# The first projection's leading groups taken without the norm's factor, and its input rewritten behind them through PSUM

**Trace summary.** How to read it: one execution, slowest core, us unless ns; L and a number is a source line. 1 busy time by engine, 2 the same in 40 slices (tenths; PEclk the granted TensorE clock), 3 DMA queues, 4 the chain that set the end, 5 groups by cost and what they waited for, 6 DMA issues and landing times.

```text
span 2295.4 us, 27675 instructions
## 1 busy us (share of the span) xinstructions
PE 2233.8 (97%) x11176; PEld 1834.7 (80%) x11176; DVE 899.7 (39%) x1574; ACT 897.9 (39%) x1488; POOL 908.9 (40%) x387
## 2 busy tenths in 40 slices
PE   7999779999999999999999999999999999999998
PEld 6789677778888888888888888767888888888887
DVE  5375434544564540136332114361644223233201
ACT  4544544554454442244223223463426433322311
POOL 3321242224544454456444444124443444444442
PEclk9999989999999999999999999999999999999999
DMA  4200231114233333232333333113331223333331
GB/s 157 83 28 29 78 127 56 49 49 133 83 91 97 98 111 101 74 92 83 101 101 92 110 92 99 45 41 107 93 92 39 91 92 101 92 94 104 96 101 46
DMA packets 54991, 197.95 MB, mean 86 GB/s; under 512 B 6352, under 2 KB 7248, under 8 KB 54480
## 3 DMA queue, kind: packets, MB, share of 16 engines
q1 hardware_dynamic: 52416, 188.77, 26.8%
q10 hardware_dynamic: 2448, 7.41, 0.9%
HBM read 194.06 MB, written 2.10 MB: 85 GB/s over the span
## 4 chain that ended last, share of the span: by engine, by line
PE 90%; DVE 5%; POOL 2%; ACT 2%; issue 1%; DMA 1%; ACTq 0%; DVEq 0%; SPq 0%
PE dense L738 15%; PE dense L740 15%; PE dense L739 15%; PE misc L738 5%; PE misc L740 5%; PE misc L739 5%; PE misc L679 3%; PE misc L681 2%; PE misc L680 2%; POOL h L630 2%; PE dense L718 1%; PE dense L722 1%; PE dense L721 1%; PE dense L679 1%; PE dense L680 1%; PE dense L681 1%
## 5 line engine op out<-in xcount | busy, mean ns | idle before, releaser
L642 POOL TENSOR_TENSOR w_lo<-raw,w_hi 128x1024 fp32r<-128x1024 f32 x349 | 857.9, 2470 | 1241.6 <-ACT w_hi L1297 1186.0
L1297 ACT ACTIVATE w_hi<-raw 128x1024 fp32r<-128x1024 f32 x352 | 361.8, 1050 | 158.8 <-PE dense L740 87.5
L738 PE MATMUL dense<-u_hi,w_hi 128*128 128x512 f32 x872 | 343.5, 394 | 2.1 <-DVE slot L1960 1.1
L740 PE MATMUL dense<-u_hi,w_lo 128*128 128x512 f32 x872 | 339.4, 389 | 0.0
L739 PE MATMUL dense<-u_lo,w_hi 128*128 128x512 f32 x848 | 330.1, 389 | 0.0
L738 PE MATMUL dense<-a_hi,w_hi 128*128 128x512 f32 x528 | 205.4, 389 | 0.0
L739 PE MATMUL dense<-a_lo,w_hi 128*128 128x512 f32 x528 | 205.4, 389 | 0.0
L740 PE MATMUL dense<-a_hi,w_lo 128*128 128x512 f32 x528 | 205.4, 389 | 0.0
L738 PEld LDWEIGHTS dense<-u_hi,w_hi 128*128 128x128 f32 x872 | 163.7, 188 | 38.9 <-issue 3.8
L740 PEld LDWEIGHTS dense<-u_hi,w_lo 128*128 128x128 f32 x872 | 163.7, 188 | 34.1
L739 PEld LDWEIGHTS dense<-u_lo,w_hi 128*128 128x128 f32 x848 | 159.2, 188 | 35.3 <-issue 2.4
(11 more groups left out here) (450 smaller groups left out, 3985.1 us busy)
## 6 DMA issues: line engine op xcount, KB each, us to landing
raw<-in_weights SPq DMA_DIRECT2D x352, 512.0 KB, 3.6
h<-in_x SPq DMA_DIRECT2D x4, 512.0 KB, 6.1
alibi<-in_alibi ACTq DMA_DIRECT2D x1, 2048.0 KB, 7.4
h<-in_x ACTq DMA_DIRECT2D x2, 1024.0 KB, 6.8
out<-result SPq DMA_DIRECT2D x8, 256.0 KB, 2.2
masks_in<-in_masks ACTq DMA_DIRECT2D x1, 512.0 KB, 9.1
p_raw<-in_p ACTq DMA_DIRECT2D x1, 512.0 KB, 3.5
mvb<-in_mvb ACTq DMA_DIRECT2D x1, 512.0 KB, 3.1
```

Source lines behind the costliest of these rows:

```text
L642: nc.gpsimd.tensor_tensor(w_lo[:, s % SPLITS, :, :], raw[:, s % RAWS, :, :], w_hi[:, s % SPLITS, :, :].bitcast(F32), ALU.subtract).then_in ...
L738: mm(out, hi, src_hi[:, i, :], start=(i == 0), stop=False)
L740: last = mm(out, lo, src_hi[:, i, :], start=False, stop=(i == k - 1))
L1297: f(w_hi[:, s % SPLITS, :, :], raw[:, s % RAWS, :, :], ACT.Copy).then_inc(w_part, 1)
```

**Starting point.**

- time, median of 3 runs (lowest to highest): 2301.77 us (2300.68 to 2304.97)
- profiled execution: 2297.24 us, span 2295.4 us
- TensorE busy: 2233.8 us, 97% of the span
- VectorE, ScalarE, GpSimd busy: 899.7, 897.9, 908.9 us (39%, 39%, 40%)
- mean granted TensorE clock: 0.991 of full speed
- chain that ended last: TensorE 90%, VectorE 5%, GpSimd 2%, ScalarE 2%, issue 1%, DMA 1%
- input transfers (512 KB), issue to landing: 6.1 us in the median of four
- weight slabs (512 KB), issue to landing: 3.6 us in the median
- load of an activation table on ScalarE: 1.28 us

**Computes.**

```python
def rmsnorm(x, w):
    y = x * lax.rsqrt(jnp.mean(x * x, axis=-1, keepdims=True) + EPS)
    return y * w

u = rmsnorm(x, norm_mix_pre)                       # 512 x 1024
(qa, ka, va, za, ba, aa, qb, ...) = jnp.split(u @ w_in, offs, axis=-1)
qkv = jax.nn.silu(causal_dwconv(jnp.concatenate([qa, ka, va], -1), conv_w))
q, k, v = jnp.split(qkv, 3, axis=-1)
q = l2norm(q) * dk ** -0.5                         # per head of 128
k = l2norm(k)
...                                                # the rest of both blocks is untouched
```

**Patch.** The first projection's four leading groups take `x` times the gain, without the norm's factor, as soon as a chunk has landed. The factor's sums are made on TensorE inside these groups, ahead of chunks 6 and 7 of the first of them. VectorE then copies the factor to SBUF (`r_first`), rewrites all eight chunks of `u` with the factor for the groups behind (the scaled chunk passes through two PSUM banks instead of SBUF slots), and multiplies the outputs of the first four groups by the factor, one ahead of each convolution. The leading matmuls on constants and the wait for the whole norm ahead of the projection are gone. The vector table and the first four weight slabs are loaded in turn with the input on one queue; identity, ones and the masks are loaded later. The outputs of `qkv` rotate over five PSUM banks instead of four.

```diff
         @block.sync
-            for i in range(4):
-                sp.dma_start(h[:, 2 * i:2 * i + 2, :], t["x"][...]).then_inc(x_loaded[i], 16)
-            for s in range(NSLABS):
-                if s >= RAWS:
-                    sp.wait_ge(*split_of(s - RAWS))
+            sp.dma_start(vec[:, 0:NVEC], t["vec"]).then_inc(x_loaded[0], 16)
+            for s in range(4):
+                sp.dma_start(raw[:, s, :, :], t["weights"][s]).then_inc(w_loaded[s], 16)
+                sp.dma_start(h[:, 2 * s:2 * s + 2, :], t["x"][...]).then_inc(x_loaded[s], 16)
+            sp.dma_start(ident[:, :], t["ident"]).then_inc(in_loaded, 16)
+            sp.dma_start(ones[:, :], t["ones"]).then_inc(in_loaded, 16)
+            for s in range(RAWS, NSLABS):
+                sp.wait_ge(*split_of(s - RAWS))
...
         @block.tensor
-            pe.wait_ge(in_loaded, 48)
-            norm_row("pre0", busy=(16, 2, 12))
-            dense("qkv", u_hi, u_lo, (u_ready, 0), length_sum)
+            dense("qkv", u_hi, u_lo, (u_ready, 0), length_sum, row="pre0", row_at=((0, 6), (0, 7)), again=DC, dst=misc[2])
...
         @block.scalar
+            def early_act():
+                f(spare_col, one_col, ACT.Sqrt)
+                for c in range(DC):
+                    act.wait_ge(x_loaded[c // 2], 16 if c >= 2 else 32)
+                    f(u_hi[:, c, :], h[:, c, :], ACT.Copy, scale=V("mix_pre", c)).then_inc(u_part, 1)
+                    if c % 2 == 0:
+                        feed_to(c // 2 + 1)
+                    square("pre0", c, h[:, c, :])
+                root("pre0", misc[2])
...
-            act.dma_start(vec[:, 0:NVEC], t["vec"]).then_inc(in_loaded, 16)
-            act.dma_start(ident[:, :], t["ident"]).then_inc(in_loaded, 16)
-            act.dma_start(ones[:, :], t["ones"]).then_inc(in_loaded, 16)
+            act.wait_ge(pool_step, 3)
+            act.wait_ge(x_loaded[0], 32)
+            early_act()
             act.dma_start(masks_in[:, :, :], t["masks"]).then_inc(c_loaded, 16)
             act.dma_start(rowmask[:, :], t["rowmask"]).then_inc(c_loaded, 16)
-            act.wait_ge(pool_step, 3)
-            norm_act(0, 0)
-            split_hi(0, "qkv")
+            rewrite_hi(0, "qkv", misc)
             for c in range(13):
                 if c < 12:
                     after_group("qkv", c)
+                    if c < 4:
+                        act.wait_ge(qs_done, c + 1)
...
         @block.vector
-            for c in range(1, DC):
-                add_squares("pre0", c)
-            norm_apply(0, "mix_pre", (0, 0))
+            dve.wait_ge(x_loaded[0], 32)
+            for c in range(DC):
+                late_lo(c, "mix_pre", 0)
+                if c >= 1:
+                    add_squares("pre0", c)
+            late_inverse("pre0", r_first, misc[2])
+            rewrite("mix_pre", DC, misc[2], misc)
+            dve.wait_ge(in_loaded, 32)
             TT(pair_of[:, 0:8], ident[:, 0:8], ident[:, 32:40], ALU.add)
             TT(pair_of[:, 8:12], ident[:, 64:68], ident[:, 96:100], ALU.add)
+            def first_scaled(c):
+                dve.wait_ge(dense_done, group_of("qkv", c))
+                out = out_bank("qkv", c)
+                TT(out[:, :], out[:, :], r_first[:, :], ALU.mult).then_inc(qs_done, 1)
+            first_scaled(0)
             for c in range(12):
+                if c + 1 < 4:
+                    first_scaled(c + 1)
                 dve.wait_ge(cv_lin, c + 1)
                 ...                                   # the three operations of the convolution
```

More of the change, by code:

```diff
@@ L242, in build @@
         r_sb = arena("r_sb", 86, [S])
+        r_first = arena("r_first", 24, [S])
         p_raw = at("p_raw", 88 * KB, [2, S])
@@ L315, in build @@
         u_read = sem("u_read")
+        qs_done = sem("qs_done")
         po_copy = sem("po_copy")
@@ L381, in build @@
         hid_done = sem("hid_done")
-        kvc_done = sem("kvc_done")
         kvc_copied = sem("kvc_copied")
@@ L558, in build @@
             bank_of[START[f"proj_m{m}"][1]] = 6 + m % 2
+        for c in range(12):
+            bank_of[START["qkv"][1] + c] = (0, 1, 2, 3, 7)[c % 5]
         for c in range(2):
@@ L602, in _ @@
         def _(sp):
-            for i in range(4):
-                sp.dma_start(h[:, 2 * i:2 * i + 2, :], t["x"][:, 2 * i:2 * i + 2, :]).then_inc(x_loaded[i], 16)
-            for s in range(NSLABS):
-                if s >= RAWS:
-                    sp.wait_ge(*split_of(s - RAWS))
+            sp.dma_start(vec[:, 0:NVEC], t["vec"]).then_inc(x_loaded[0], 16)
+            for s in range(4):
+                sp.dma_start(raw[:, s, :, :], t["weights"][s]).then_inc(w_loaded[s], 16)
+                sp.dma_start(h[:, 2 * s:2 * s + 2, :], t["x"][:, 2 * s:2 * s + 2, :]).then_inc(x_loaded[s], 16)
+            sp.dma_start(ident[:, :], t["ident"]).then_inc(in_loaded, 16)
+            sp.dma_start(ones[:, :], t["ones"]).then_inc(in_loaded, 16)
+            for s in range(RAWS, NSLABS):
+                sp.wait_ge(*split_of(s - RAWS))
                 sp.dma_start(raw[:, s % RAWS, :, :], t["weights"][s]).then_inc(w_loaded[s % RAWS], 16)
@@ L686, in dense @@
             def dense(name, src_hi, src_lo, k_ready=None, after=None, row=None, row_at=((4, 0), (4, DC // 2)),
-                      again=None):
+                      again=None, dst=misc[3]):
                 def row_step(m, i):
                     if row and (m, i) == row_at[0]:
-                        row_sums(row, misc[3])
+                        row_sums(row, dst)
                     if row and (m, i) == row_at[1]:
-                        row_spread(row, misc[3])
+                        row_spread(row, dst)
                 tile, g0 = START[name]
@@ L766, in row_sums @@
             def row_sums(name, dst):
+                if name == "pre0":
+                    pe.wait_ge(in_loaded, 32)
                 r = NORMS.index(name)
@@ L1000, in compress @@
                                   start=(m == 0), stop=(m == 1))
-                last.then_inc(kvc_done, 1)
+                last.then_inc(hid_tr, 1)
             def nsa():
@@ L1242, in _ @@
             norm_row("post0", busy=(6, 2, 14))
-            dense("up", u_hi, u_lo, (u_ready, DC), row="pre1")
+            dense("up", u_hi, u_lo, (u_ready, 2 * DC), row="pre1")
             dense("down", a_hi, a_lo, (a_ready, 0))
@@ L1248, in _ @@
             dense("ple2", p_hi, p_lo)
-            dense("ple_gate_a", u_hi, ug_lo, (u_ready, 2 * DC))
+            dense("ple_gate_a", u_hi, ug_lo, (u_ready, 3 * DC))
             dense("ple3", p_hi, p_lo)
@@ L1257, in _ @@
             norm_row("post2", busy=(10, 2, 14))
-            dense("up1", u_hi, u_lo, (u_ready, 3 * DC), row="pre2")
+            dense("up1", u_hi, u_lo, (u_ready, 4 * DC), row="pre2")
             dense("down1", a_hi, a_lo, (a_ready, FC))
-            dense("wq", u_hi, u_lo, (u_ready, 4 * DC), row="pre3", row_at=((0, 2), (0, 3)), again=5 * DC)
+            dense("wq", u_hi, u_lo, (u_ready, 5 * DC), row="pre3", row_at=((0, 2), (0, 3)), again=6 * DC)
             dense("wk", u_hi, u_lo)
@@ L1279, in _ @@
             dense("out", mg_hi, mg_lo, (mg_ready, 0))
-            dense("up2", u_hi, u_lo, (u_ready, 6 * DC), row="pre4", row_at=((0, 2), (0, 3)))
+            dense("up2", u_hi, u_lo, (u_ready, 7 * DC), row="pre4", row_at=((0, 2), (0, 3)))
             dense("down2", a_hi, a_lo, (a_ready, 2 * FC))
@@ L1313, in norm_act, with rewrite_hi @@
                         feed(layer, c)
[L1314 to L1317, removed]
+                    act.wait_ge(h_ready, ready + c + 1)
                     square(f"pre{n}", c, h[:, c, :])
-                if n == 0:
-                    feed_to(1)
                 root(f"pre{n}")
-            def split_hi(k0, name):
-                feed_to((START[name][0] + 4 * DC - 1) // SLAB + 1)
+            def early_act():
+                f(spare_col, one_col, ACT.Sqrt)
                 for c in range(DC):
-                    act.wait_ge(ux_done, k0 + c + 1)
-                    f(u_hi[:, c, :], slot[4 + c % 2][:, :], ACT.Copy).then_inc(u_part, 1)
-            def rewrite_hi(k0, name):
+                    act.wait_ge(x_loaded[c // 2], 16 if c >= 2 else 32)
[4 more added lines that the diff above has]
+                root("pre0", misc[2])
+            def rewrite_hi(k0, name, scaled=slot[4:6]):
                 slabs = (START[name][0] + 4 * DC - 1) // SLAB + 1
@@ L1336, in rewrite_hi @@
                     if c < DC - 1:
-                        act.wait_ge(u_read, c + 1)
+                        act.wait_ge(u_read, (DC - 1) * k0 // DC + c + 1)
                     else:
                         act.wait_ge(dense_done, group_of(name, 3))
-                    f(u_hi[:, c, :], slot[4 + c % 2][:, :], ACT.Copy).then_inc(u_part, 1)
+                    f(u_hi[:, c, :], scaled[c % 2][:, :], ACT.Copy).then_inc(u_part, 1)
             def late_act(n, ready, gain, name, layer=None):
@@ L1434, in _ @@
                     if i == 0:
```

(39 more changed lines are left out.)

**Predicted.** TensorE was taken to bound this stretch in program order; group 5 beginning 6 us later plus 2 us of low clock made 8 us, so 2309 us, 8 times in 10 between 2302 and 2315 us.

**Effect.** The kernel needs nearly the same time, 0.33% more.

The changed kernel takes 2308.67 us (median of 13 runs, 2306.97 to 2315.14); the kernel before took 2301.47 us beside it (13 runs, 2297.06 to 2304.97). The ratio is 1.0033 with a 95% interval of 1.0024 to 1.0041: slower by about 7.6 us. The profiled execution took 2306.97 us with a span of 2305.1 us. TensorE is busy for 2232.6 us of it, against 2233.8 before, so the engine has no more to do; it is the waiting that grew.

What follows compares the result with a forecast made beforehand.

Steps and rivals of the forecast that it cites:

- the start: TensorE's first projection matmul: at about 11.5 us instead of 23.0, with the first slab and chunk landed near 6 us.
- The factor: Norm's factor in PSUM at about 36 us, ahead of the last chunk, with 2.7 us of unscaled TensorE work left.
- chunk 0: First chunk of the leading groups' projection matmuls on TensorE: about 3 us.
- The rewrite: VectorE rewrites u at 0.75 + 0.69 us a chunk, with the copy some 13 us; fifth group follows until about 49.5 us.
- The sums: First length sums want three VectorE convolutions, so group 5 begins 13 us behind the rewrite, at about 62.5 us.
- The clock: Idle TensorE comes back at clock 0.50, at the start or before group 5: another 2 us.
- 6 + 2 us: Group 5 begins 6 us later than before, plus 2 us for TensorE's low clock; the sum is 8 us.

**Why the prediction was right.**

**Outcome.** The forecast was a change for the worse by about 8 us, to 2309 us; measured were 2308.67 us, 7.6 us more than before by the ratio. The main cause is the one it named: the norm's factor comes late (38.2 us), VectorE then has the rewrite of the input and behind it the first convolutions to do in one line, and TensorE stands before length sums that need three of them. TensorE waits 2.7 us for that line in the fifth group and 6.3 us before the sums, and group 5 (the sixth, behind these sums) begins at 63.6 instead of 56.3 us. With the rewrite left out the kernel took 2300.9 us, level with the kernel before; with only the sums moved behind the next group it took 2302.39 us. Both remove the same wait, so these gains should not be added; no run did both.

The path was right. That the sum came out within 1 us is partly luck: single terms were off by 1 to 3 us, in both directions, as the next paragraphs show.

**The gain at the front is real, and smaller than the step that follows takes.** TensorE starts the projection 8.7 us earlier (14.3 instead of 23.0 us) but ends the four leading groups only 5.3 us earlier (40.9 instead of 46.2 us): the sums and the spread of the factor now lie inside them (0.94 and 1.05 us), and the first thirteen matmuls come 0.43 us apart instead of 0.23, which is 2.6 us; a wait of 0.8 us for the second chunk, which the kernel before had, is gone. The forecast had put the start at 11.5 us. That was 2.8 us too early, since it let the first chunk land near 6 us; issued at 1.65 us behind the vector table and the first weight slab, the chunk was first used at 8.67 us. The steps from there to the first matmul took 5.6 us, about the 5.5 us that the forecast gave them.

**The factor.** Forecast for 36 us, it stood at 38.2 us. The forecast added up the start (11.5 us), chunk 0 (3 us), the seven other chunks (19.4 us) and the factor's sums (2 us). This sum has a slip: the factor is spread ahead of the last chunk, so only six of the seven belong in it, and it should have come to 33.2 us. Against that the start came 2.8 us later and chunk 0 took 5.3 us (14.29 to 19.55), 2.3 us more, at the spacing of the lower clock. The 2.7 us of the last chunk, counted where they don't belong, hid about half of these two errors, which is luck.

**The rewrite.** Forecast at 13 us, it took 12.0 us, at 0.76 + 0.68 us a chunk on VectorE, as in the trace of the kernel before (0.75 + 0.69). The fifth group, 24 matmuls or 5.5 us at full pace, takes 9.9 us (41.15 to 51.09) because it follows the rewrite, which gives it a chunk every 1.4 us. Where the scaled chunks went through SBUF the rewrite took 16.0 us, as three subtractions with both inputs in SBUF were held by GpSimd's slab operations (about 2.08 us each instead of 0.68). This is the lock that the Trainium skill describes in "SBUF — State Buffer", in the section on terms: the port pair that both engines use is "held for the full instruction"; the traces here agree, with VectorE operations that end behind GpSimd's.

**The sums.** The way from the end of the rewrite to group 5 was forecast at 13 us and measured at 13.5 (50.1 to 63.6 us). It is VectorE's multiplications (0.6 to 0.7 us each) and first three convolutions (2.3 us each), which end at 59.6 us, then ScalarE's steps to 61.55 us and the last of the three sums. In the kernel before this line began at 44.87 us, while TensorE still worked on the leading groups, so only 1.6 us of waiting showed. When the factor came one chunk earlier, group 5 began 25.4 us behind it, as in the changed kernel, and the time fell by about 3 us: the front decides when the line starts, and the line decides the rest.

**The clock.** The forecast gave 2 us for TensorE at half clock, at the start or before group 5. It came at both places: the 2.6 us at the start are told above, and in the stretch from 53 to 64 us the granted clock is 0.55 in the mean (the lower level is 0.50, 1.2 of 2.4 GHz); it fell during a wait of 4.2 us. All three sums take 2.04 to 2.08 us where the last took 1.10 before, but the first two lie between waits and cost nothing by it. The third loses 0.9 us, and the first matmuls of group 5 lose 0.4 us more. The 0.9 us lie within the 13.5 us above. So group 5 was 7.3 us late (63.6 instead of 56.3 us), against a forecast of 6 + 2 us.

**What became of it at the end.** The sums behind group 5 begin at 69.35 instead of 61.62 us: 7.7 us of delay there, and 7.6 us at the end by the ratio, so nearly nothing of the rest takes the loss back. Single executions differ by some microseconds behind it. In the first feed-forward norm TensorE waited 1.3 us for VectorE's sum of squares in the profile after the change, 0.2 us before it and 3.6 us with the sums moved; in this last profile seven additions on VectorE took 11.7 us, beside GpSimd's slab operations, instead of 9.5. That can be why moving the sums gained only 6 us in time where about 7 were gained at the seventh group; one profile doesn't show it for all executions.

**What to carry to other kernels.**

Work that is started earlier without a factor has to be repaired later: count the repair on the engine that does it, and ask what else of the critical line stands behind it there. Taking a norm out of the way of the matmuls did not pay here, as the factor was ready with too little unscaled work left to cover the rewrite: 2.7 us were left for 12. On an engine that executes in program order, small steps that depend on a slow helper (here, three sums over partitions) are better placed as far back as their users allow: moving them by one group gave back about 6 us of the 7.6 lost. That brought the kernel level with the one before, not ahead of it.

**What was not expected of the hardware.**

- Two VectorE additions of only 8 and 4 columns with both inputs in SBUF took 1.86 and 2.42 us while GpSimd worked without a pause, and 0.16 us each without it. They took as long as subtractions of 512 columns held in the same way (2.08 us): the time was set by when GpSimd's operation ended, not by their own length.
- The first thirteen matmuls came 0.43 us apart, the spacing of the lower clock (107 to 112 us before the change), but the stretch shows a granted clock of 1.00:

```profile
14.20:17.90 3.70, 3.61 (x9) 1.00 0.62 218
```

  The column has no reading there. In each of the five profiles with this front the trace's first record of the clock, a full one, comes just where the spacing falls to 0.23 us (at 20.0 us here, 19.7 without the rewrite, 16.2 with the sums moved, 17.0 with the earlier factor, 19.0 with the SBUF slots), and the view counts the time ahead of it as full. So at the very start of the program the spacing tells the pace. Between 7 and 13 matmuls came at the slow spacing, from one execution to another.
